# Layer 0's bf16 weight copies written over four items, not three, in a two-layer streaming encoder

**Trace summary.** One profiled execution on the slowest core, in us unless ns is written; L12 is line 12 of the kernel. 1 busy time (PEld: TensorE's weight loads), 2 busy tenths in 40 slices (PEclk: granted clock), 3 DMA queues, 4 the chain that ended last, 5 costly groups with the idle time before them and its releaser, 6 DMA issues.

```text
span 3355.1 us, 59111 instructions; the slowest of 8 cores (3339.7 to 3355.1 us)
## 1 busy us (share of the span) xinstructions
PE 3248.5 (97%) x16802; PEld 1581.8 (47%) x17029; DVE 2078.0 (62%) x3147; ACT 1747.7 (52%) x3733; POOL 1200.5 (36%) x1923
## 2 busy tenths in 40 slices
PE   5998999999999999999999999999999999999999
PEld 2443444444444444455557544444444444445555
DVE  4563847658474665747566575674847567584746
ACT  5453645546464554646455554554636455463634
POOL 2351614326161442625244251342515134251403
PEclk8999999999999999999999999999999999999999
DMA  9899987767687685779767645445454544546564
GB/s 193 180 184 230 214 205 235 190 212 175 192 227 203 195 196 198 177 238 228 241 200 267 207 166 162 180 133 196 144 189 166 168 175 134 188 145 218 185 212 141
DMA packets 124089, 644.92 MB, mean 192 GB/s; under 512 B 21088, under 2 KB 29952, under 8 KB 68672
## 3 DMA queue, kind: packets, MB, share of 16 engines
q1 hardware_dynamic: 109296, 555.83, 49.9%
q0 software_dynamic: 14480, 85.31, 15.6%
HBM read 661.92 MB, written 91.94 MB: 225 GB/s over the span
## 4 chain that ended last, share of the span: by engine, by line
PE 87%; DMA 5%; issue 2%; DVE 2%; ACT 2%; POOL 1%; SPq 0%; ACTq 0%; DVEq 0%; POOLq 0%
PE psb L530 34%; PE psb L555 18%; PE psb L489 12%; PE psb L498 6%; PE psb L512 5%; PE psb L360 3%; PE psb L376 3%; PE psb L465 2%; DMA wslot<-wun 2%; DMA wslot<-wsc 1%; PE psb L445 1%; DMA wsc<-wslot 1%; DVE xn L841 1%; DMA xmid<-xb 1%; PE psb L369 1%
## 5 line engine op out<-in xcount | busy, mean ns | idle before, releaser
L530 PE MATMUL psb<-xn,wslot 128*128 128x512 bf16 (+3 forms) x6244 | 1253.5, 361 | 13.0 <-DMA wslot<-wun 3.9
L530 PEld LDWEIGHTS psb<-xn,wslot 128*128 128x128 bf16 x6336 | 619.2, 98 | 642.3 <-issue 17.7
L776 ACT ACTIVATE ub<-psb,pv 128x512 f32<-128x512 f32 (+3 forms) x792 | 581.2, 742 | 361.5 <-PE psb L530 352.6
L555 PE MATMUL psb<-actT,wslot 128*128 128x512 bf16 (+3 forms) x3118 | 645.6, 361 | 7.1 <-issue 2.4
L990 DVE SCALAR_TENSOR_TENSOR ub<-psb,pv,ub 128x511 f32<-128x511 f32 (+3 forms) x792 | 552.6, 698 | 129.6 <-ACT histp L779 119.9
L993 DVE SCALAR_TENSOR_TENSOR ub<-psb,pv,ub 128x510 f32<-128x510 f32 (+3 forms) x792 | 556.1, 702 | 85.3 <-DVE ub L990 3.7
L489 PE MATMUL psb<-xn,wslot 128*128 128x512 bf16 (+3 forms) x2272 | 501.3, 361 | 7.0 <-DMA wslot<-wun 3.9
L1216 POOL TENSOR_TENSOR actT<-ub 128x512 bf16<-128x512 f32 (+3 forms) x396 | 466.4, 1180 | 2.8 <-POOL ub L1198 2.8
L555 PEld LDWEIGHTS psb<-actT,wslot 128*128 128x128 bf16 x3168 | 302.0, 98 | 340.5 <-issue 50.9
L747 ACT ACTIVATE sgb<-psb,pv 128x512 f32<-128x512 f32 (+3 forms) x288 | 186.4, 650 | 528.0 <-PE psb L489 510.1
L965 DVE TENSOR_TENSOR sgb<-psb,sgb 128x512 f32<-128x512 f32 (+3 forms) x288 | 185.2, 645 | 369.4 <-PE psb L498 262.7
(11 more groups left out here) (112 smaller groups left out, 2645.8 us busy)
## 6 DMA issues: line engine op xcount, KB each, us to landing
wslot<-wsc SPq DMA_DIRECT2D x336, 1024.0 KB, 6.8
wslot<-wsc SPq DMA_DIRECT2D x127, 704.0 KB, 5.1
wslot<-wun POOLq DMA_DIRECT2D x40, 1024.0 KB, 18.0
wsc<-wslot SPq DMA_DIRECT2D x21, 1024.0 KB, 14.2
wsc<-wun POOLq DMA_DIRECT2D x76, 256.0 KB, 6.0
xb<-xT SPq DMA_DIRECT2D x12, 1024.0 KB, 8.1
xmid<-xb SPq DMA_DIRECT2D x48, 256.0 KB, 7.8
xb<-xmid SPq DMA_DIRECT2D x12, 1024.0 KB, 6.0
```

Of the source, the lines that this page charges most:

```text
L530: return pe.matmul(out=psb[b][:, 0:N], lhsT=wu[:, k, lo:lo + 128], rhs=xn2[:, k, 0:N], start=(k == 0), stop=(k == 7))
L555: ins = pe.matmul(out=psb[b][:, 0:N], lhsT=wd[:, k, :], rhs=actT[:, k, 0:N], start=(k == 0), stop=(k == 21))
L776: act.activation(out=ub[j % 4][:, half, 0:N], in_=ps[:, 0:N], func=ACTF.Identity, bias=pvc(l, OFF_CB + c, 1), scale=pvc(l, OFF_CW[2] + c, ...
```

**Timings so far.**

- time, median of 3 runs: 3583.72 us (3361.3 to 3687.33)
- the profiled execution: time, span: 3356.59 us, 3355.1 us
- spans of the 8 cores: 3339.7 to 3355.1 us
- PE busy: 3248.5 us, 97%
- DVE, ACT, POOL busy: 62%, 52%, 36%
- DMA: 644.92 MB, mean 192 GB/s
- `wslot<-wun`, 1024 KB: issue to landing: 18.0 us (median)
- `wslot<-wsc`, 1024 KB: 6.8 us
- `wsc<-wslot`, 1024 KB: 14.2 us
- 0 to 60 us: PE busy, DMA share: 27.80 us, 0.91
- 300 to 360 us: PE busy, granted clock, DMA share: 52.53 us, 0.94, 0.98
- 360 to 420 us: 59.68 us, 1.00, 0.95
- 540 to 600 us: 59.68 us, 1.00, 0.74

**Computes.**

```python
D_MODEL = 1024; BATCH = 2; SEQ = 16384; DEPTH = 2; DEC_BATCH = 8; DEC_SEQ = 16; D_FF = 2816

def trunk_layer(x, pos, kv_cache, pool_hist, conv_hist, lp):
    xn = rms_norm(x, lp['norm_mix'])
    proj = xn @ lp['w_in']
    q, k, v, pin, gates = jnp.split(proj, cuts, axis=-1)
    q = rms_norm(q.reshape(B, T, N_Q_HEADS, HEAD_DIM), lp['q_norm'])
    k = rms_norm(k.reshape(B, T, N_KV_HEADS, HEAD_DIM), lp['k_norm'])
    a = swa_prompt(q, k, v, lp['sinks'])      # or swa_sample with the cache; window of 128, chunks of 64
    pl = pool_mixer(p_ext, pos, lp['w_pool'], lp['pool_scale'])
    ya = a @ lp['w_br_attn']
    yb = pl @ lp['w_br_pool']
    g = jax.nn.sigmoid(gates.reshape(B, T, N_BRANCHES, D_MODEL) + lp['gate_bias'])
    mix = (g[:, :, 0] * ya + g[:, :, 1] * yb) @ lp['w_out']
    x = x + mix
    y, conv_state = conv_ffn(rms_norm(x, lp['norm_ffn']), conv_hist, lp['w_up'], lp['conv_w'], lp['conv_b'], lp['w_down'])
    x = x + y
    return x, k_state, v_state, pool_state, conv_state

def conv_ffn(xn, conv_hist, w_up, conv_w, conv_b, w_down):
    h = xn @ w_up                              # then a causal depthwise conv of width 3
    gate, val = jnp.split(hc, 2, axis=-1)
    y = (jax.nn.gelu(gate, approximate=False) * val) @ w_down
```

**Patch.** Each unit gets an entry in a table `WB`, the item in which it is stored; up to and with that item it is cast from the input. Item 0 stores units 0, 3, 28 and 29; item 1 units 7, 12, 16, 20 and 24; item 2 units 1, 4, 8, 9, 10, 14, 18, 21, 22 and 26; item 3 the other eleven. Before, items 0, 1 and 2 stored ten each. The units cast in items 0 to 3 go from 30, 20, 10 and 0 to 30, 26, 21 and 11, and the loads from the copy from 0, 10, 20 and 30 to 0, 4, 9 and 19. The casts of layer 1's copy start at item 4, with up to 26 quarter units in an item where there were 22 from item 3 on.

```diff
--- before.py
+++ after.py
@@ -34,6 +34,11 @@
 NU = 30
 USZ = [4096] * 8 + [4096, 2048] + [4096] * 11 + [4096] + [2816] * 8 + [4096]
 WC1_ROUND = 4
+
+WB = {u: 3 for u in range(NU)}
+WB.update({u: 0 for u in (*U_Y, U_DN + 6, U_DN + 7)})
+WB.update({u: 1 for u in (U_OUT + 1, U_UP + 2, U_UP + 6, U_UP + 10, U_DN + 2)})
+WB.update({u: 2 for u in (U_G1[0], U_G1[1], U_PIN, U_KV, U_UP, U_UP + 4, U_UP + 8, U_Q, U_DN, U_DN + 4)})
 
 
 class Count:
@@ -281,11 +286,11 @@
 
             i, u = seq[n]
             l = items[i]["l"]
-            return l * NU + u, u == U_WBR or (l == 0 and i <= u % 3)
+            return l * NU + u, u == U_WBR or (l == 0 and i <= WB[u])
 
         def has_store(n):
             i, u = seq[n]
-            return items[i]["l"] == 0 and i == u % 3 and u != U_WBR
+            return u != U_WBR and items[i]["l"] == 0 and i == WB[u]
 
         def landed(n):
 
@@ -1048,7 +1053,7 @@
 
             def casts(it, k):
 
-                if it["l"] == 0 and it["i"] >= 3:
+                if it["l"] == 0 and it["i"] >= 4:
                     for _ in range(k):
                         cast()
 
@@ -1153,7 +1158,7 @@
 
             def gates(it, nxt):
                 i = it["i"]
-                casts(it, 4)
+                casts(it, 3)
                 if nxt:
                     if not nxt["lead"]:
                         t = it["tiles"][-1]
@@ -1203,7 +1208,7 @@
                         next(later, None)
                     if j % 2 == 0 and 0 < j < 20:
                         f = j // 2 - 1
-                        casts(it, 2 if f % 3 == 0 else 1)
+                        casts(it, 2)
                         loads((i, U_UP + f))
                 product(it, 21)
                 casts(it, 2)
@@ -1274,7 +1279,7 @@
                         c = C[f"w_store{s}"]
                         wait_once(c, c.to(seq[n - NSLOT][1]))
                 if items[i]["l"] == 0:
-                    c = C[f"w_store{place[u % 3, u] % NSLOT}"]
+                    c = C[f"w_store{place[WB[u], u] % NSLOT}"]
                     wait_once(c, c.to(u))
                 else:
                     if u in U_Y:
```

**After the run.** New time over old: 1.0036, so close to no change.

The changed kernel took 3376.35 us (median of 7 runs, 3372.36 to 3707.41); the kernel before, in the same series, 3362.95 us (7 runs, 3361.09 to 3687.33). The ratio is 1.0036, 95% interval 1.0022 to 1.005: about 12 us slower. The forecast was 3347 us, in a range of 3332 to 3368. The profiled execution took 3384.46 us, 8 us over the median; its cores spread more than before, 3346.9 to 3382.9 us against 3339.7 to 3355.1.

A forecast was written before the change was run, and what follows sets the result against it. TensorE was taken to bound the kernel except at its start, where the DMA engines do. From the profiled 3356.6 us, some 8 to 14 of 17 us saved in item 0 gave about 3347 us, range 3332 to 3368.

The forecast's parts named there:

- What bounds the start: Kernel start: items 0 and 1 together lose 31 us to the DMA engines; TensorE bounds the rest.
- Stores taken out of item 0: Item 0: fewer stores cut DMA time by 17 us, from 214 to 197; some 8 to 14 us come back.
- The step that failed: item 1: Item 1: DMA time with x goes from 186 to 191 us, below the 195 us period, so hidden behind TensorE.
- Items 2 and 3 hidden: Items 2 and 3: DMA time goes from 157 to 188 and 129 to 163 us, below the 195 us period.
- The quarter casts are far from any limit.: Layer 1's copy, from item 4: four more quarter casts per item stay far from any limit; no time given.
- The strongest way to the other side: Item 2's gates stall on casts; items 1 and 2 lose some 30 us, giving 3375 us; no chance of its own.

**Why the prediction was wrong.**

The forecast was 3347 us, a little faster than the 3361 of before; the kernel got slower by a ratio of 1.0036, about 12 us. The main cause is that units which the kernel before had begun to load as bf16 copies in item 1 are cast from fp32 there once more, in a stretch where the 16 DMA engines were already busy 93% of the time. With six of them turned back into loads of the same size (of another unit's copy, so with wrong weights in item 1), and nothing else changed, the kernel took 1.0004 of the time before, 11 us less, and item 1 fell from 223.1 to 208.5 us (mean of 8 cores).

Two parts were measured by kernels of their own. Casting the six units in item 1 costs 1.0036 less 1.0004, 11 us. The later and denser quarter casts of layer 1, put alone into the kernel before, cost 8 us (ratio 1.0024). What is left of the 12 us, 1.0004 less 1.0024, is a gain of 7 us; it was not measured by itself, and the 7.2 us that item 0 gained, with fewer stores in it, is of its size. Each ratio has an interval of about 0.0012 to either side (4 us) and each difference one of about 6 us. Nor do the parts simply add: the same six casts put into the kernel before cost it 5.7 us (ratio 1.0017), and with the new table the later quarter casts are better than the old ones, by 11 us.

- **What bounds the start.** The prediction said that items 0 and 1 are slowed by the DMA engines and the rest by TensorE. Right: item 1 ran at a DMA share of 0.94 before and 1.00 after on core 4 (0.98 in the mean of 8 cores), items 2 and 3 within 2 us of the 195 us that TensorE takes.
- **Stores taken out of item 0.** The prediction gave 17 us less DMA time there (214 to 197) and expected 8 to 14 of it back. Within item 0's period it went only from 180.3 to 174.7 us, as a part of item 0's units passes ahead of it and its last stores behind it. Item 0 did fall, from 188.8 to 181.6 us, on all 8 cores the same, which is the pace that TensorE keeps there (the prediction had put it at 178). But 7 us were all it had to give: of the some 20 us that items 0 and 1 lost in the 8 cores' mean, 13 were lost in item 1. The prediction had 31 for the two, on the slowest core and by its 178, and had not split them.
- **The step that failed: item 1.** The prediction let its DMA time go from 186 to 191 us, under the 195 us of TensorE, and called it hidden. Measured, it went from 193.9 to 218.5, and the period from 208.2 to 223.1. Three things were mis-sized. The units were counted by the item that uses them, though they pass up to six slots ahead, and the next item's key, value, pooling and query weights are read a whole item early: 25.9 MB were cast within item 1's time, not 24.8, and 7.7 MB more than before, not 5.8. The plain transfers in it were 17.2 MB, not 12.6, since item 0's last stores and its x land there. And a megabyte cast cost 6.5 us, not 6.1. Such a stretch is not free: TensorE waited 18.5 us in it, where it had waited 9.0, and ran at a granted clock of 0.96 where it had run at 0.98 (means of 8 cores). The prediction should also have seen that 186 us "under 195" could not be right, as item 1 took 208 us already.
- **Latency, not only volume.** With the engines full, the last store of item 0's x took 32.6 us to land and the load behind it 22.2; ScalarE stood 21.0 us for it, TensorE 7.3 us for ScalarE. Moving item 0's last two unit stores six units earlier took this wait out of item 1; the kernel took 1.002 of the time before, 5 us less than the changed one (good to 6 us), and items 0 to 2 took 6 us less, while other waits for casts came in its place. So part of what item 1 lost is probably due to the place of two stores, though a little of their traffic moved with them.
- **Items 2 and 3 hidden.** Right, at 196.7 and 195.3 us with 169.7 and 164.8 us of DMA time, where the prediction had 188 and 163. But it held only because layer 1's quarter casts had left item 3: with them put back there, item 3 took 213.6 us at a DMA share of 0.98, and the kernel 1.0069.
- **"The quarter casts are far from any limit."** Wrong, and the prediction gave it no number. It holds for items 4 to 6, whose periods did not change. Items 7 and 8 have 384 columns, so TensorE takes about 150 us where the weights are as many bytes as ever: 127.8 us of DMA time in 150.3 before. With 26 quarter casts instead of 22, 5.3 MB instead of 4.0, item 7 took 156.5 us and item 8 159.4 instead of 157.9. Letting each quarter cast wait for the one eight before rather than four took GpSimd's waits away and 2.8 of item 7's 6.2 us; the rest went with late unit loads on some cores. Why three cores of eight kept it and five did not stays open.
- **The strongest way to the other side.** The prediction put a stall into item 2's gates, had items 1 and 2 lose some 30 us, and priced it at 3375 us. The mechanism, casts that overfill the engines, was that measured; the item was one too late, and the time was nearly right by luck: items 1 and 2 lost 16 us more than before, item 0 gave 7 back and not 8 to 14, and the quarter casts, which it left out, added 8. Its figure of 5 us of TensorE for a unit of the gates was too low as well: 12 matmuls passed every 2.6 us in item 1, and a unit has 32, so 6.9 us. The way got no chance of its own, and the range ended below it, at 3368.

The Trainium skill (DMA: Bandwidth & Descriptors, "SWDGE vs HWDGE vs iDMA") says that inside each DMA engine the transfers issued by GpSimd and those issued by the other engines sit in different internal queues, which are served in turn. No run here shows the turns. What the trace shows is that transfers from the other engines slow down beside casts: the x stores of SyncE, 256 KB each, landed in a median of 12.7 us where they took 7.8 with fewer casts in flight.

**What to carry to other kernels.**

Spreading writes over more rounds of a ring also keeps the dearer source in use for longer: price both (here 3.0 us of engine time per MB for the stores saved, and 6.2 to 6.5 against 3.0 for the loads replaced) and book them in the time at which they pass, not under the item that uses them. A stretch that already takes longer than the compute engine needs has little slack, whatever the sum of its transfers says. Check background work against the shortest item of the loop, not the usual one.

**What the runs showed of the hardware that was not expected.**

The price of a cast is not fixed. Unit casts cost 6.2 us of engine time per MB written in item 1 before, at a DMA share of 0.93, and 6.5 after, at 0.98. The quarter casts from DRAM to DRAM cost 5.8 to 6.1 us per MB in items 5 and 6 of the three kernels that issue 22 an item, and 7.2 to 7.4 in the five that issue 26, two in each step of the up projection, though the share was only about 0.7 and 0.8 and no unit was cast there. What makes them dearer stays open. A high share need not cost time by itself: item 0 after the change ran at 0.96 and at TensorE's pace, where item 1 before it lost 13 us at 0.93. The load on one stretch also spreads the cores: item 1 took 206 to 212 us over the 8 cores before and 212 to 233 after, and since the slowest core is what counts, the time rose by more than the mean would say in the profiled execution (27.8 us for the slowest core, 18.2 for the mean).
